# Three stages of a hybrid diffusion trunk layer reordered: a folded Fourier transform, split products in the output projection, and overlapped borders between expert pairs

### What is the reference?

```python
def gdn_chunked(q, k, v, g, beta, s0):            # per head and direction
    a = where(strict, einsum('nid,njd->nij', k * beta, k) * decay, 0)
    u = triangular_solve(a + eye, v * beta)       # blocks of the inverse are solved row by row
    w = triangular_solve(a + eye, k * beta * exp(G))
    ...
    def step(S, xs):
        v_new = u_c - w_c @ S
        o = qd_c @ S + qk_c @ v_new
        S = S * gl_c + kd_c.T @ v_new

def fourier_mix(f):                               # f (1024 tokens, 256): 4 groups of 64
    fg = f.reshape(B, T, 4, 64)
    return real(fft2(fg, axes=(1, 3), norm='ortho')).reshape(B, T, 256)

def merge_branches(branches, gate_in, w_branch, w_out):
    proj = einsum('btiw,iwd->btid', stack(branches, 2), w_branch)
    return sum(sigmoid(gate_in) * proj, axis=2) @ w_out

x = x + g1 * merge_branches(...)
h2 = modulate(rmsnorm(x, norm2_g), sh2, sc2)
scores = sigmoid(h2 @ w_router)                   # 16 experts, two taken per token
# rows are sorted by expert into blocks of 128; per block:
y = (silu(xb @ w_g[e]) * (xb @ w_u[e])) @ w_d[e]
x = x + g2 * (weighted sum of the two rows of y)
```

### What does the change do?

Delta phase: every batch of solved rows is finished one step earlier. Fourier phase: token t and token 1024 - t are added and subtracted, so that the cosine and sine matrices are needed for 512 tokens and 512 outputs only; the token in the middle and the output in the middle are done by small products with alternating signs, and the two halves of the output are the sum and the difference of an even and an odd part. The input weights come in four parts, and the loop over k is the outer one. Merge phase: six of the eight row blocks of w_out are loaded in its last units. Output phase: the projection is split into three single-pass products with high and low parts made by ScalarE and VectorE; the transposes of tile t - 1 stand after the fifth of the eight k of tile t; the scores go to PSUM columns of their own, and the sigmoid is one instruction at the end; x and the residual share a ring of four tiles. Expert phase: both blocks' rows are loaded ahead of the weights; ScalarE alone copies the results, and the result of a pair's second block is copied and stored in the next turn of the loop, after the first three chunks of weights have been split there; every block of ys lies one place further down, and the gather in the last phase reads it there.

```diff
@@ -1392,7 +1392,7 @@
-        FILL = {-1: (1, 19, 23), 0: (1, 23, 26), 1: (1, 26, 29), 2: (1, 29, 32), 3: (2, 1, 19), 4: (2, 19, 25), 5: (2, 25, 29), 6: (2, 29, 32)}
+        FILL = {-1: (1, 19, 25), 0: (1, 25, 29), 1: (1, 29, 32), 2: (2, 1, 19), 3: (2, 19, 25), 4: (2, 25, 29), 5: (2, 29, 32)}
@@ -1462,69 +1462,99 @@
 
 def phase_fourier(nc, g, ctx):
+    HS = S // 2
+    NH = HS // P
     wf = sb("wf", [P, KD, BW])
     fT = sb("fT", [P, 2, S])
+    fold = sb("fold", [P, 2, 2, HS])
     bd = sb("bd", [P, 2, P])
-    Z = sb("Z", [P, NL, 2, 2, P])
-    dft = sb("dft", [P, 2, 2, S])
-    e = g.fo
+    Z = sb("Z", [P, NH, 2, 2, P])
+    Zm = sb("Zm", [1, 2, P])
+    alt = sb("alt", [1, HS + 1])
+    sign = sb("sign", [P, 1])
+    odd = sb("odd", [P, 2, HS])
+    dft = sb("dft", [P, NH, 2, HS])
     @block.sync
     def _(sp):
-        sp.dma_start(wf[:, :, :], g.w_in.rearrange("(k p) n -> p k n", p=P)[:, :, COL_F:COL_F + BW]).then_inc(e.w_loaded, 16)
-        sp.dma_start(bd[:, :, :], g.k_bdft.rearrange("a p i -> p a i")).then_inc(e.w_loaded, 16)
-        for t in range(NL):
-            if t >= 2:
-                sp.wait_ge(e.dft_used, t - 1)
-            sp.dma_start(dft[:, t % 2], g.k_dft[:, t * P:(t + 1) * P, :].rearrange("a p i -> p a i")).then_inc(e.dft_loaded[t % 2], 16)
+        wv = g.w_in.rearrange("(k p) n -> p k n", p=P)[:, :, COL_F:COL_F + BW]
+        for m in range(4):
+            sp.dma_start(wf[:, 2 * m:2 * m + 2, :], wv[:, 2 * m:2 * m + 2]).then_inc(e.w_loaded[m], 16)
+        sp.dma_start(bd[:, :, :], g.k_bdft.rearrange("a p i -> p a i")).then_inc(e.bd_loaded, 16)
+        sp.dma_start(alt[:, :], g.k_alt).then_inc(e.bd_loaded, 16)
+        sp.dma_start(sign[:, :], g.k_alt[:, 0:P].rearrange("o p -> p o")).then_inc(e.bd_loaded, 16)
+        for t in range(NH):
+            sp.dma_start(dft[:, t], g.k_dft[:, t * P:(t + 1) * P, :].rearrange("a p i -> p a i")).then_inc(e.dft_loaded[t], 16)
 
     @block.tensor
     def _(pe):
-        pe.wait_ge(e.w_loaded, 32)
+        for k in range(KD):
+            if k % 2 == 0:
+                pe.wait_ge(e.w_loaded[k // 2], 16)
+            for c in range(2):
+                for j in range(2):
+                    i = pe.matmul(g.ps[:, 2 * c + j, :], wf[:, k, c * P:(c + 1) * P], g.hT[:, k, 512 * j:512 * j + 512], start=(k == 0), stop=(k == KD - 1))
+                    if k == KD - 1:
+                        i.then_inc(e.f_done, 1)
+        pe.wait_ge(e.bd_loaded, 48)
+        pe.wait_ge(e.f_kept, 4)
         for c in range(2):
-            for j in range(2):
-                for k in range(KD):
-                    i = pe.matmul(g.ps[:, 2 * c + j, :], wf[:, k, c * P:(c + 1) * P], g.hT[:, k, 512 * j:512 * j + 512], start=(k == 0), stop=(k == KD - 1))
-                i.then_inc(e.f_done, 1)
-        pe.wait_ge(e.f_kept, 4)
-        for t in range(NL):
+            i = pe.matmul(g.ps[0:1, 3, c * P:(c + 1) * P], fT[:, c, HS:HS + 1], bd[:, 0, :], start=True, stop=True)
+        i.then_inc(e.zm_done, 1)
+        for t in range(NH):
+            pe.wait_ge(e.folded, 4)
             if t >= 2:
                 pe.wait_ge(e.z_kept, t - 1)
             for a in range(2):
                 for c in range(2):
-                    i = pe.matmul(g.ps[:, t % 2, (2 * a + c) * P:(2 * a + c + 1) * P], fT[:, c, t * P:(t + 1) * P], bd[:, a, :], start=True, stop=True)
+                    i = pe.matmul(g.ps[:, t % 2, (2 * a + c) * P:(2 * a + c + 1) * P], fold[:, c, a, t * P:(t + 1) * P], bd[:, a, :], start=True, stop=True)
             i.then_inc(e.z_done, 1)
-        for t in range(NL):
+        pe.wait_ge(e.zm_kept, 1)
+        for c in range(2):
+            pe.matmul(g.ps[:, 4 + c, :], Zm[0:1, c, :], alt[0:1, 0:HS], start=True, stop=False)
+            pe.matmul(g.ps[:, 2 + c, 0:1], Zm[0:1, c, :], alt[0:1, HS:HS + 1], start=True, stop=False)
+        for t in range(NH):
             pe.wait_ge(e.z_kept, t + 1)
-            pe.wait_ge(e.dft_loaded[t % 2], 16 * (t // 2 + 1))
+            pe.wait_ge(e.dft_loaded[t], 16)
+            for c in range(2):
+                pe.matmul(g.ps[:, 2 + c, 0:1], Z[:, t, 0, c, :], sign[:, :], start=False, stop=(t == NH - 1))
             for a in range(2):
                 for c in range(2):
-                    for j in range(2):
-                        i = pe.matmul(g.ps[:, 4 + 2 * c + j, :], Z[:, t, a, c, :], dft[:, t % 2, a, 512 * j:512 * j + 512],
-                                      start=(t == 0 and a == 0), stop=(t == NL - 1 and a == 1))
-            i.then_inc(e.dft_used, 1)
+                    i = pe.matmul(g.ps[:, 4 + 2 * a + c, :], Z[:, t, a, c, :], dft[:, t, a, :], start=(t == 0 and a == 1), stop=(t == NH - 1))
+        i.then_inc(e.dft_done, 1)
 
     @block.scalar
     def _(act):
-        act.wait_ge(e.w_loaded, 32)
-        for c in range(4):
-            act.wait_ge(e.f_done, c + 1)
-            act.activation(fT[:, c // 2, 512 * (c % 2):512 * (c % 2) + 512], g.ps[:, c, :], ACT.Copy).then_inc(e.f_kept, 1)
+        for n in range(4):
+            act.wait_ge(e.f_done, n + 1)
+            act.activation(fT[:, n // 2, 512 * (n % 2):512 * (n % 2) + 512], g.ps[:, n, :], ACT.Copy).then_inc(e.f_kept, 1)
+        act.wait_ge(e.dft_done, 1)
+        for c in range(2):
+            act.activation(odd[:, c, :], g.ps[:, 6 + c, :], ACT.Copy).then_inc(e.odd_kept, 1)
 
     @block.vector
     def _(dve):
-        for t in range(NL):
+        for c in range(2):
+            dve.wait_ge(e.f_kept, 2 * c + 2)
+            ahead, behind = fT[:, c, 1:HS], fT[:, c, S - 1:HS:-1]
+            dve.tensor_copy(fold[:, c, 0, 0:1], fT[:, c, 0:1])
+            dve.memset(fold[:, c, 1, 0:1], 0.0)
+            dve.tensor_tensor(fold[:, c, 0, 1:HS], ahead, behind, ALU.add).then_inc(e.folded, 1)
+            dve.tensor_tensor(fold[:, c, 1, 1:HS], ahead, behind, ALU.subtract).then_inc(e.folded, 1)
+        dve.wait_ge(e.zm_done, 1)
+        dve.tensor_copy(Zm[:, :, :].rearrange("p c i -> p (c i)"), g.ps[0:1, 3, 0:2 * P]).then_inc(e.zm_kept, 1)
+        for t in range(NH):
             dve.wait_ge(e.z_done, t + 1)
             dve.tensor_copy(Z[:, t].rearrange("p a c i -> p (a c i)"), g.ps[:, t % 2, :]).then_inc(e.z_kept, 1)
-        dve.wait_ge(e.dft_used, NL)
+        dve.wait_ge(e.dft_done, 1)
+        dve.tensor_copy(g.brT[:, 6:8, HS], g.ps[:, 2:4, 0])
         for c in range(2):
-            for j in range(2):
-                dve.tensor_copy(g.brT[:, 6 + c, 512 * j:512 * j + 512], g.ps[:, 4 + 2 * c + j, :])
+            dve.wait_ge(e.odd_kept, c + 1)
+            dve.tensor_tensor(g.brT[:, 6 + c, 0:HS], g.ps[:, 4 + c, :], odd[:, c, :], ALU.add)
+            dve.tensor_tensor(g.brT[:, 6 + c, S - 1:HS:-1], g.ps[:, 4 + c, 1:HS], odd[:, c, 1:HS], ALU.subtract)
@@ -1558,6 +1588,7 @@
+            if u >= 3 * KD + 2 and u - 3 * KD - 2 < WO_EARLY:
+                k = u - 3 * KD - 2
+                sp.wait_ge(e.proj_done, 3 * KD)
+                sp.dma_start(g.wo_raw[:, k, :], g.w_out[k * P:(k + 1) * P, :]).then_inc(g.out_ahead.wo_loaded, 16)
+        sp.wait_ge(g.out_ahead.wo_loaded, 16 * WO_EARLY)
@@ -1730,13 +1766,18 @@
 def phase_out(nc, g, ctx):
-    wo = sb("wo", [P, KD, D])
-    xt = sb("xt", [P, 2, D])
-    junk = sb("junk", [P, D])
+    at = lambda n, s, d, offset: nc.alloc_sbuf_tensor_at("ou_" + n, s, d, offset=offset).ap()
+    wo_high = sb("wo_high", [P, KD, D], F32R)
+    wo_low = at("wo_low", [P, KD, D], F32R, g.region_at)
+    WO_EARLY = 6
+    y_high = sb("y_high", [P, 2, KD, P], F32R)
+    y_low = at("y_low", [P, KD, S], F32R, g.yT_at)
+    x1a, x1b = at("x1a", [P, 2, D], F32, g.z_at), at("x1b", [P, 2, D], F32, g.region_at + 4 * KD * D)
+    x1r = [x1a[:, 0], x1a[:, 1], x1b[:, 0], x1b[:, 1]]
-    hTt = sb("hTt", [P, KD, P])
+    hTt = sb("hTt", [P, 2, KD, P])
@@ -1747,107 +1788,153 @@
-        sp.dma_start(wo[:, :, :], g.w_out.rearrange("(k p) n -> p k n", p=P)).then_inc(e.w_loaded, 16)
-        sp.dma_start(a2[:, :], g.norm2_g.partition_broadcast(P)).then_inc(e.w_loaded, 16)
-        sp.dma_start(wr[:, :, :], g.w_router.rearrange("(k p) n -> p k n", p=P)).then_inc(e.w_loaded, 16)
-        for t in range(NL):
-            if t >= 2:
-                sp.wait_ge(e.x1_done, t - 1)
-            sp.dma_start(xt[:, t % 2], g.x[0, t * P:(t + 1) * P, :]).then_inc(e.x_loaded[t % 2], 16)
+        for k in range(WO_EARLY, KD):
+            sp.dma_start(g.wo_raw[:, k, :], g.w_out[k * P:(k + 1) * P, :]).then_inc(e.wo_loaded[k % 2], 16)
         for t in range(NL):
             sp.wait_ge(e.x1_done, t + 1)
-            sp.dma_start(g.x1_dram[t * P:(t + 1) * P, :], g.x1[:, t, :]).then_inc(e.x1_stored, 16)
-        sp.wait_ge(e.x1_stored, 16 * NL)
+            sp.dma_start(g.x1_dram[t * P:(t + 1) * P, :], x1r[t % 4]).then_inc(e.x1_stored[t % 4], 16)
+        for s in range(4):
+            sp.wait_ge(e.x1_stored[s], 16 * NL // 4)
+
+    @block.gpsimd
+    def _(pool):
+        pool.dma_start(a2[:, :], g.norm2_g.partition_broadcast(P)).then_inc(e.w_loaded, 16)
```

(207 more changed lines are left out.)

16 lines of the change are left out of this document (9 added, 7 removed).

### What did one profiled run look like?

One profiled execution on the slowest core, in us unless ns is written; L12 is line 12 of the kernel. 1 busy time (PEld: TensorE's weight loads), 2 busy tenths in 40 slices (PEclk: granted clock), 3 DMA queues, 4 the chain that ended last, 5 costly groups with the idle time before them and its releaser, 6 DMA issues. The chain is left out here.

```text
span 2768.2 us, 29393 instructions
## 1 busy us (share of the span) xinstructions
PE 2096.3 (76%) x10232; PEld 1619.5 (59%) x10232; DVE 1470.4 (53%) x2086; ACT 888.0 (32%) x1395; POOL 327.8 (12%) x388
## 2 busy tenths in 40 slices
PE   5988797788784246765989999987870787888780
PEld 1877575577343245754458888863440576767670
DVE  1445465687444575754032444442223687878685
ACT  4332133566013311111021121101120566666570
POOL 0000221000000333421010222220002000000002
PEclk8998799799895567767999999998885899989895
DMA  6221561210100532111232333322014545597738
GB/s 229 71 32 23 148 203 35 65 35 18 31 15 9 135 75 49 41 35 58 74 98 86 86 86 86 86 66 77 20 69 162 204 181 182 180 346 286 271 114 318
DMA packets 220953, 303.48 MB, mean 110 GB/s; under 512 B 71196, under 2 KB 139692, under 8 KB 218796
## 3 DMA queue, kind: packets, MB, share of 16 engines
q1 hardware_dynamic: 188240, 233.89, 25.9%
q0 software_dynamic: 15136, 45.76, 5.9%
q10 hardware_dynamic: 17472, 22.42, 2.4%
HBM read 233.78 MB, written 61.47 MB: 107 GB/s over the span
## 5 line engine op out<-in xcount | busy, mean ns | idle before, releaser
L1607 PE MATMUL ps<-me_h_high,me_w_high 128*128 128x512 f32 x512 | 199.5, 390 | 0.0
L1608 PE MATMUL ps<-h_low,me_w_high 128*128 128x512 f32 x512 | 199.4, 390 | 0.0
L1609 PE MATMUL ps<-me_h_high,me_w_low 128*128 128x512 f32 x512 | 199.2, 389 | 0.0
L2114 PE MATMUL ps<-ex_w_high,ex_x_high 128*128 128x512 f32 x384 | 162.5, 423 | 45.1 <-DVE ex_x_low L2241 45.1
L2235 DVE TENSOR_TENSOR ex_w_low<-ex_Wg,ex_w_high 128x1024 fp32r<-128x1024 f32 x96 | 116.2, 1220 | 83.6 <-ACT ex_w_high L2171 81.1
L2115 PE MATMUL ps<-ex_w_low,ex_x_high 128*128 128x512 f32 x384 | 158.3, 412 | 0.0
L2116 PE MATMUL ps<-ex_w_high,ex_x_low 128*128 128x512 f32 x384 | 157.6, 410 | 0.0
L1646 ACT ACTIVATE me_gs<-ps 128x1024 f32<-128x1024 f32 x32 | 32.9, 1027 | 358.7 <-PE ps L1609 358.7
L2171 ACT ACTIVATE ex_w_high<-ex_Wg 128x1024 fp32r x96 | 100.5, 1060 | 134.0 <-DMA ex_Wg<-moe_w_gate 70.8
L1791 PE MATMUL ps<-ou_wo,yT 128*128 128x512 f32 x256 | 128.4, 666 | 6.6 <-DMA ou_wr<-w_router 6.6
L1689 DVE TENSOR_TENSOR region<-me_gs,ps 128x1024 f32<-128x1024 f32 x24 | 29.3, 1222 | 172.4 <-ACT me_gs L1646 172.4
(11 more groups left out here) (422 smaller groups left out, 4698.5 us busy)
## 6 DMA issues: line engine op xcount, KB each, us to landing
ex_Wg<-moe_w_gate SPq DMA_DIRECT2D x16, 2048.0 KB
ex_Wu<-moe_w_up SPq DMA_DIRECT2D x16, 2048.0 KB, 10.6
ex_Wd<-moe_w_down SPq DMA_DIRECT2D x16, 2048.0 KB, 9.1
xs<-region SPq DMA_DIRECT2D x16, 1024.0 KB, 10.4
me_w_raw<-w_in SPq DMA_DIRECT2D x32, 512.0 KB, 4.8
ex_xt<-xs SPq DMA_DIRECT2D x24, 512.0 KB, 9.9
ys<-ex_yo ACTq DMA_DIRECT2D x24, 512.0 KB, 6.4
region<-w_mod POOLq DMA_DIRECT2D x43, 256.0 KB, 3.3
```

What stands on the lines that cost most here:

```text
L1607: pe.matmul(g.ps[:, s + j, :], wh, h_high[:, k, cols], start=(k == 0), stop=False)
L1608: pe.matmul(g.ps[:, s + j, :], wh, h_low[:, k, cols], start=False, stop=False)
L1609: i = pe.matmul(g.ps[:, s + j, :], wl, h_high[:, k, cols], start=False, stop=(k == KD - 1))
L2114: pe.matmul(out, x_high[s][:, k, :], wh, start=(k == 0), stop=False)
```

### How long did it take before?

| what | value |
|---|---|
| median of 3 runs | 2766.35 us (2763.61 to 2775.88) |
| profiled execution | 2770.15 us, span 2768.2 us |
| busy share of the span | PE 76%, VectorE 53%, ScalarE 32%, GpSimd 12% |
| Fourier phase, 1298 to 1412 us | products with fo_dft 55.10 us, first product at 1307.68 |
| merge phase, 1412 to 1849 us | PE busy 436.77 of 437.00 us, 1,912 products of 512 columns, mean clock 0.99 |
| output phase, 1849 to 2097 us | PE busy 175.21 of 248.00 us, mean clock 0.79 |
| a pair of expert blocks, 2275 to 2320 us | PE busy 37.71, VectorE 35.12, ScalarE 29.74 of 45.00 us, clock 0.92 |
| last 68 us of the span | PE busy 3.21 us, VectorE 36.24 |

### What was expected?

Four stages were taken as bound differently: VectorE's waits in delta, TensorE in Fourier, tile time in output, borders in experts. Savings 31 + 40 + 58 + 40 - 6 = 163 us gave 2603 us, range 2560 to 2650.

### Did it help?

Faster: a run takes 7.8% less time than it did.

The kernel takes 2553.52 us (median of 4 runs, 2550.47 to 2558.32) against 2767.88 us for the kernel before (4 runs): the ratio is 0.9224, with a 95% interval of 0.9198 to 0.925.

The account below looks back on a forecast made before the run.

Parts of the forecast that it names:

- Direction and parts: Whole kernel: four stages change, 163 us less in sum; chance of faster 0.97, within half a per cent 0.02, slower 0.01.
- Output stage: Output stage: seven tiles at minus 8 us, first tile some 10 us earlier, tail nothing; minus 58 to 66, 58 taken.
- the price of a tile after the change: Output stage: a tile falls from 25 to 16 us, with 11 us of split products and 3.4 us of scores.
- The condition it named: Output stage: 16 us a tile holds if VectorE's and ScalarE's chain of about 11 us lets the transposes start.
- the split into three single-pass products: Output stage: 48 split products at 0.23 us take 11 us a tile, where products took 16.85.
- Delta stage: Delta scan: VectorE's 18.71 us wait goes, some 5 us of the 20.07 us wait stay; minus 31 us.
- Fourier stage: Fourier stage, bound by TensorE: transform products fall from 55.10 to about 18 us; minus 40 us with the smaller terms.
- The other terms: Fourier stage: half the narrow products go (4 us), weights arrive in parts (4 us), folding and unfolding add 4 us.
- Experts: Expert stage: 12 shorter borders plus the first pair give minus 40 us; the last store adds 6.
- The size of the border: Borders between expert pairs: 8.7 us without products become about 6; minus 2.5 to 3.5 us in each of 12.
- the 6 us charged for the last store: End of the expert stage: the last store now follows the idle iterations, plus 6 us.
- The strongest way to the other side: Output and experts: TensorE's clock stays at half, borders widen by 4 us; 90 us lost together, about 2785 us.

### Why was the prediction too cautious?

The kernel went from 2767.9 to 2553.5 us. The main cause is in the output stage, 78.8 of the 214 us, and there the removal of one wait of TensorE in each tile of 128 tokens together with the lower clock that came behind it. In the kernel before, ScalarE copied a tile's turned rows only after the residual, the square, a table load and the root of the next tile; TensorE stood still for 4.88 us, then did the scores in 3.3 to 3.6 us and the next products in 15.4 to 17.0. Moving those copies forward in the kernel before, with nothing else but the sigmoids gathered at the end, took it from 2766.35 to 2722.08 us. Putting the copies back late in the kernel after, with the sigmoids left at the end, took it from 2553.5 to 2615.7 us. The table load is a small part of the wait: in the stage's first tile, which has none ahead of the root, TensorE waited 3.79 us. The other parts are smaller: the earlier solved rows of the delta stage 43 us (undone alone, 2596.8 us), the folded Fourier transform 41.7, the expert stage with the end 42.2, the split products of the output stage 18 (float32 products in their place, 2571.4 us).

- Direction and parts: right. Faster was forecast, from four stages, and all four gained; merge and routing stayed within 0.5 us. What failed is the size: 163 us forecast, 214 measured, with a range that ended at 2560.
- Output stage, the largest miss, 58 us forecast and 78.8 measured. The step that failed is the price of a tile after the change: 16 us, made of 11 us of split products, the transposes and 3.4 us of scores. It measured 14.29 us, because the scores took 1.86 us. The 3.4 us had been read from a tile in which TensorE had just stood still for 4.88 us, and most of them ran at 1.2 GHz: the granted clock over these scores was 0.54 of 2.4 GHz, and 1.00 over those of the kernel after. The same holds for the products: the 32 records of a tile took 15.4 to 17.0 us behind that wait and, with the wait down to 0.88, 13.98 in four tiles of six. With the copies late again the wait was 7.34 us, the scores 3.60, the first products 0.43 us apart instead of 0.23, and by an estimate from these 3.3 of the 10.2 us that a tile lost were clock. The Trainium skill says in "TensorE: Matmul & The Clock Gate", under "HAM oscillation — how this bites in real kernels", that TensorE's waits inside a loop can make it start each turn at the lower clock; here the trace agrees, with 0.54 behind the wait and 0.81 as the stage's mean granted clock before, and 0.91 after.
- The rest of that stage's sum. The forecast's own terms gave more than the 58 us it took: seven tiles at 8 us and 10 us for the first tile are 66, and 25 less 16 us is 9 a tile and not 8. The choice of the lower end cost 8 of the 20.8 us missed. Measured, the seven intervals between the ends of the tiles' projections took 163.9 us before and 99.2 after (64.7 less, nearly all of it in six tiles of 25.0 us that became 14.3), the first projection ended 12.3 us sooner after the stage's first product, where 10 were forecast, and the tail lost 2. The condition it named, that VectorE and ScalarE have a tile's rows normalised in time for the transposes, held: TensorE waited 0.44 us for them.
- What the stage's gain is not: the split into three single-pass products was expected to carry it (16.85 to 11 us). Measured by putting float32 products back into the new order, it is 2.1 us a tile, 18 us in all, because float32 products without waits take 14 us and not 16.85. Putting the transposes behind the products again cost 6.0 us in the stage and 13 by the medians.
- Delta stage, 31 us forecast and 43.1 measured. The mechanism was right: the line that spreads the solved rows over the steps, undone alone, took the kernel from 2553.5 to 2596.8 us. The term was undersized in two ways. It counted only the two waits of 18.71 and 20.07 us, of which 5 us were to stay, and that alone gives 33.8 and not 31; measured, the first went and the second shrank to 5.83, which is 33. In addition the two short waits of 3.96 and 3.29 us near the start went; with the line undone they came back with the long ones. The last step's wait fell from 5.23 to 3.74 us, but not through this line, as it stayed at 3.74 with the line undone. VectorE's work in the scan stayed the same (176.8 us busy in both).
- Fourier stage, 40 us forecast and 41.7 measured: right, and its main term too. The transform was to fall from 55.10 to about 18 us with six small products, and took 18.0 us with twelve. The other terms were small and a little off: the weights in parts gave 2.8 us (4 forecast), the narrow products with folding 2.3, and unfolding cost 0.7 (together no change forecast). No run undid this part alone; the cut of the two traces gives it.
- Experts, 34 us net forecast and 42.2 measured. The size of the border was right: over the eleven borders products resume 6.3 us after the first transposes instead of 9.4, and a pair takes 42.8 us instead of 46.2, which is at the upper end of the 2.5 to 3.5 us forecast. That ScalarE's new order did it is argued from the traces, since no run undid it. The loads did not: with the second block's rows loaded behind the weights again a pair still took 42.7 us. They gave the first pair its 6.3 us; with them put back it took 58.5 us instead of 51.0. The step that failed is the 6 us charged for the last store, which now follows the idle turns of the loop. The last result does wait for them: its copy starts only when the zero blocks have landed, and from the last of their stores to the first gather of the last phase it is 9.6 us instead of 5.6. But ScalarE now issues the first of them 2.9 us before the last product ends, where it was 2.2 us after it, and that pays the 4 us back. From the end of the last product to the first sum of the last phase it is 25.4 us before and 24.9 after (2703.2 to 2728.6 and 2492.0 to 2516.9).
- The strongest way to the other side, the clock staying at half in the new output stage and in the borders' first chunks and the borders wider by 4 us, came in one part of three: the first products after a border still take 0.63 us a record, as before, but the output stage's clock rose, and the borders shrank.
- Left open: 6.3 us ahead of the delta scan, where the code is the same. The scan's first product starts at 1002.0 us in the one profile of the kernel before, at 995.7 in that of the kernel after, at 993.4 to 997.4 in five kernels made from the kernel after, and at 998.2 in one made from the kernel before. That leans towards the program before being a few microseconds later, but with one profile each the runs don't settle it.

### What carries over to other kernels?

Read the duration of a short instruction beside the wait ahead of it: if TensorE stood still just before, the row shows the lower clock, and taking away the wait also takes away that. Add the terms of an estimate up as written: here two stages were put down at 11 us less than their own terms gave. In a pipelined loop place the small copy that another engine waits for ahead of the next tile's long chain, not behind it. A function that needs another table can run once at the end; what that gave by itself was not measured here. When work fills gaps, count all the gaps, the short ones too, and end the filling early enough for a round trip through memory.
